# All low parts of the tail's weight blocks on GpSimd

## The diff under test

The table that assigns the low parts of the tail's 34 half blocks is replaced. Before, eight of its letters were V: the second halves of blocks 16, 17, 19, 21, 25 and 27 and both halves of 18. All are P now. Order, buffers and loads stay. The waits of TensorE follow `splits_lo`.

```diff
-TAIL_LO = "PV PV VV PV PP PV PP PP PP PV PP PV PP PP PP PP PP".split()
+TAIL_LO = ["PP"] * 17
```

## What the kernel has to compute

```python
def layer_ab(x, norm_g, w_in, rel_bias, f_bias, w_out):
    proj = rms_norm(x, norm_g) @ w_in
    ...
    y = jnp.concatenate([ya, yb], axis=-1) * jax.nn.silu(gate)
    return x + y @ w_out

def layer_c(x, norm_g, w_in, sinks, w_out):
    q, k, v, gate = split_cols(rms_norm(x, norm_g) @ w_in, [W_QC, W_KVC, W_KVC, W_QC])
    ...
    y = sliding_window_sink_gqa(rope(q), rope(k), v, sinks) * jax.nn.silu(gate)
    return x + y @ w_out
```

## The kernel as it stood

| what | before |
|---|---|
| median of 3 runs | 471.08 us (469.51 to 476.86) |
| profiled execution | 466.66 us, span 464.9 us |
| TensorE busy | 393.8 us (85%) |
| VectorE busy | 314.7 us (68%) |
| ScalarE busy | 224.4 us (48%) |
| GpSimd busy | 181.5 us (39%) |
| chain that ended last | PE 54%, DVE 22%, DMA 8%, issue 7%, ACT 6% |
| GpSimd's low part of one half block, mean | 2.4 to 2.5 us (45 + 11 passes) |

### Profiler output for the unedited kernel

One profiled execution on the slowest core, in us unless ns is written; L12 is line 12 of the kernel. 1 busy time (PEld: TensorE's weight loads), 2 busy tenths in 40 slices (PEclk: granted clock), 3 DMA queues, 4 the chain that ended last, 5 costly groups with the idle time before them and its releaser, 6 DMA issues.

```text
span 464.9 us, 7186 instructions; the slowest of 8 cores (461.4 to 464.9 us)
## 1 busy us (share of the span) xinstructions
PE 393.8 (85%) x2650; PEld 366.1 (79%) x2650; DVE 314.7 (68%) x681; ACT 224.4 (48%) x415; POOL 181.5 (39%) x138
## 2 busy tenths in 40 slices
PE   0675999779998999996999999896879996878883
PEld 0675987769997999996889999896767786767772
DVE  4648935837775776665344775666875797889795
ACT  4614555146543346443325644344652756556743
POOL 0543546144002739304124400273390296554460
PEclk9979799999999999999999999999898999988898
DMA  7930040071103241004205202325970568521001
GB/s 226 322 105 1 1 151 31 29 229 62 47 3 124 91 152 49 19 3 179 92 0 182 87 6 82 74 79 165 234 252 1 189 230 307 181 91 67 27 0 45
DMA packets 15106, 48.95 MB, mean 105 GB/s; under 512 B 1744, under 2 KB 3792, under 8 KB 15072
## 3 DMA queue, kind: packets, MB, share of 16 engines
q1 hardware_dynamic: 14768, 48.31, 31.8%
q10 hardware_dynamic: 304, 0.19, 0.2%
HBM read 47.93 MB, written 0.56 MB: 104 GB/s over the span
## 4 chain that ended last, share of the span: by engine, by line
PE 54%; DVE 22%; DMA 8%; issue 7%; ACT 6%; SPq 1%; POOL 1%; DVEq 0%; ACTq 0%; POOLq 0%
PE J L686 37%; PE T L945 6%; PE S L993 4%; PE PV L1014 4%; DMA X<-in_x_own 4%; DVE KX L763 2%; DVE ssum L864 2%; DMA WVFRAW<-in_w_first 2%; DVE QD L783 1%; DMA BIAS_B<-cum_forget 1%; DVE rinv L1266 1%; PE PV L1026 1%; DVE W L630 1%; DVE hT L872 1%; DVE QD L777 1%
## 5 line engine op out<-in xcount | busy, mean ns | idle before, releaser
L630 POOL TENSOR_TENSOR W<-WRAW,W 128x1024 fp32r<-128x1024 f32 x45 | 112.4, 2515 | 126.6 <-ACT W L625 126.1
L686 PE MATMUL J<-W,hT 128*128 128x256 f32 x912 | 124.5, 291 | 1.5 <-DVE X L800 1.1
L686 PEld LDWEIGHTS J<-W,hT 128*128 128x128 f32 x912 | 116.0, 196 | 2.1 <-DVE X L800 1.3
L686 PE MATMUL J<-hT,W 128*128 128x512 f32 (+2 forms) x576 | 103.5, 340 | 0.0
L686 PEld LDWEIGHTS J<-hT,W 128*128 128x128 f32 x576 | 92.8, 196 | 7.6
L950 ACT ACTIVATE PT<-T 128x512 fp32r<-128x512 f32 (+1 forms) x72 | 33.7, 512 | 68.3 <-PE T L945 68.3
L625 ACT ACTIVATE W<-WRAW 128x1024 fp32r<-128x1024 f32 x48 | 49.1, 1051 | 0.4
L719 ACT ACTIVATE KX<-KT 64x512 fp32r<-64x512 f32 (+1 forms) x32 | 18.0, 563 | 54.8 <-DVE KT L759 54.6
L954 DVE TENSOR_TENSOR PT<-T,PT 128x512 fp32r<-128x512 f32 (+1 forms) x72 | 39.0, 579 | 6.8 <-ACT PT L950 6.5
L763 DVE TENSOR_TENSOR KX<-KT,KX 64x512 fp32r<-64x512 f32 (+1 forms) x32 | 28.5, 890 | 19.5 <-ACT KX L719 19.3
L686 PE MATMUL J<-WR,yT 128*128 128x512 f32 x144 | 39.3, 420 | 0.3 <-DVE yT L954 0.3
(11 more groups left out here) (143 smaller groups left out, 545.5 us busy)
## 6 DMA issues: line engine op xcount, KB each, us to landing
WRAW<-in_w_in SPq DMA_DIRECT2D x48, 512.0 KB, 5.2
WRRAW<-in_w_out SPq DMA_DIRECT2D x16, 512.0 KB, 4.9
xt<-in_xt SPq DMA_DIRECT2D x8, 512.0 KB, 15.7
BIAS_B<-cum_forget SPq DMA_DIRECT2D x8, 512.0 KB, 4.9
HK<-in_ext_bias SPq DMA_DIRECT2D x8, 192.0 KB, 4.2
WVFRAW<-in_w_first SPq DMA_DIRECT2D x2, 528.0 KB, 8.5
X<-in_x_own SPq DMA_DIRECT2D x1, 1024.0 KB, 16.4
HKS<-in_ext_bias SPq DMA_DIRECT2D x1, 768.0 KB, 11.3
```

The lines of the kernel that those rows point to most:

```text
L630: eng.tensor_tensor(parts[LO], raw, parts[HI].bitcast(F32), ALU.subtract)\
L686: mm = nc.tensor.matmul(J[gr.g % 3][:, 0:width(gr)], lhsT, rhs, start=(m == 0), stop=(m == per - 1))
```

## Measured

The edit cost 0.94% of the run time.

The changed kernel takes 474.71 us (median of 4 runs, 474.26 to 476.52), against 470.29 us for the kernel before on the same chip: a ratio of 1.0094, 95% interval 1.0048 to 1.0141. It is slower by about 4.4 us, within 2%. The profiled execution took 474.31 us. Some executions here fell into a slower state of the chip, whatever the kernel; ratios are taken from the others alone, so they differ a little from the quotients of the medians given beside them, which take in all runs.

What follows compares the result with a forecast made beforehand. TensorE, working in order, was taken to set the pace around the change. 3.1 us lost at block 18 and some 2.7 gained in layer 1 gave +0.4 us; forecast 471.5 us, no change, range 466.5 to 477.

Steps and rivals of the forecast that it cites:

- costly place: First output-projection block: GpSimd's passes for blocks 17 and 18 come behind bias tiles, so TensorE's nine products end six us later.
- The term for block 18: First output projection: nine products end near 345.8 us, transposes come near 350.4 instead of 347.28; 3.1 us lost.
- The wait of 3.16 us for yT: First output projection: TensorE's later wait, behind a 3.2 us remainder on VectorE, goes because that remainder is gone.
- The term for layer 1: Layer 1: GpSimd has room, and removing VectorE's three remainders ends TensorE's waits; some 2.7 us gained.
- The wait of 1.1 us for YT: Layer 1, at 376.28 us: TensorE's wait ends once VectorE's remainder is gone; 1.1 us of the gain.
- The 1.2 us before the first scores: Layer 1, before 409.13 us: about 1.2 of TensorE's 2.91 us wait ends with VectorE's remainders gone.
- The rival way to slower: GpSimd's queue falls further behind at block 18, longer passes cancel layer 1's gains: some 9 us; over-2%-slower chance 0.08.

## Looking back

### Why the forecast of no change held, and its sum did not

**The cause.** The changed kernel is slower by 0.94% (474.71 against 470.29 us) because GpSimd, which works in order, makes the low parts of block 18 and of the half before it too late: behind a bias tile that waits for a table by DMA, and behind two more tiles. TensorE needs them in the first output projection and stands idle, on the profiled core for 2.66, 3.95 and 0.66 us. Two runs show it from both sides. With only these three half blocks moved the loss is all there (ratio 1.0092, interval 1.0057 to 1.0127). With all eight on GpSimd, but block 17's half taken ahead of the tile that waits for the table and block 18 right behind that tile, the kernel is faster than before (0.9897, 0.9835 to 0.9959). An earlier load of the table was not tried.

In the mean of the eight cores, TensorE's stage from the first products of that projection to the start of its fourth part (a part is nine products here) took 20.0 us instead of 13.6, with 5.6 us of waits for GpSimd where there had been none. It also began 2.1 us earlier (329.3 against 331.4 us; one execution of each kernel, so this is not shown to be the change's work). So the fourth part came 4.3 us later, and the cores' end 4.1 us later (467.50 against 463.45).

**No change within 2%, 466.5 to 477 us: held.** The measured time lies in the range, and the forecast's costly place was the right one. But the forecast's sum was +0.4 us and the measured difference is about +4.4 us; both terms, a loss at block 18 and a gain in layer 1, were mis-sized, in the same direction. That the forecast held is owed to the width of its range: 3.2 of the 5.5 us between 471.5 and its upper end were used.

**The term for block 18: 3.1 us forecast, 6.1 measured on the profiled core.** (By its own figures, six us lost less a wait of 3.16 that goes, the term was nearer 2.8.) It set the end of the nine delayed products at 345.8 us; they ended near 347.6. It let the following transposes come at 350.4; they came at 353.35. The wait of 3.16 us for yT did go, as forecast. The fourth part, right behind these transposes, came 5.8 us later on this core and 4.3 in the mean of the eight. Two things were left out. The table was read at 334.5 us on this core, not at 333.3 as in the trace of before, and every step behind it is tied to that. And TensorE's clock fell. The stretches of 5 us, kernel before and then kernel after (busy us and instruction counts of TensorE, its weight loads, VectorE, ScalarE and GpSimd, then granted clock, DMA share, GB/s):

```profile
335.00:340.00 5.00, 5.00 (x31) 4.33 (x30) 4.86 (x11) 3.65 (x7) 4.64 (x9) 1.00 0.99 324
340.00:345.00 5.00, 4.12 (x24) 3.42 (x24) 2.37 (x4) 3.47 (x5) 4.80 (x5) 1.00 0.96 343
345.00:350.00 5.00, 2.72 (x12) 2.10 (x12) 4.86 (x11) 1.74 (x4) 4.04 (x2) 0.88 0.14 55
```

```profile
335.00:340.00 5.00, 2.20 (x9) 1.15 (x6) 2.28 (x8) 4.19 (x7) 4.62 (x9) 0.75 1.03 368
340.00:345.00 5.00, 1.19 (x3) 0.83 (x3) 0.00 (x0) 1.28 (x2) 4.80 (x6) 0.50 1.01 298
345.00:350.00 5.00, 4.34 (x15) 3.44 (x14) 1.21 (x3) 0.98 (x2) 4.80 (x7) 0.50 0.28 114
```

TensorE was busy for 2.20 and 1.19 us of two stretches, and from 340 to 350 us it was granted half speed, 1.2 of 2.4 GHz. Three products then took 1.65 us, where three took 0.95 us at full speed in another run; six transposes took 1.49 us instead of 0.96, and the next nine products 3.31 instead of 2.29. The last three products, the transposes and those nine make some 2.2 us. GpSimd's last pass ended 1.1 us later than forecast (346.1 against 345.0). Together that is the difference between 350.4 and 353.35, to within half a microsecond. The granted clock fell on every core: its mean over the stage is 0.70 to 0.84, against 0.86 to 1.00 before and 1.00 on every core in the two runs without the loss (all but block 18 moved, and all moved with the three taken sooner).

The forecast also took one core's trace for the whole, and the delayed chain begins at a DMA's landing that differs by 10 us between the cores. In the profiled execution the four cores that got the table last are the four longest (468.0 to 472.5 us; the four others 463.1 to 465.5). But the loss is not one of the slowest core alone, since the mean of the cores rose as much. With the three half blocks moved alone, too, the mean over cores and runs is 469.4 us against 465.3 before.

**The term for layer 1: 2.7 us of gain forecast, 0.3 measured.** It expected TensorE's waits for VectorE there to go with VectorE's three remainders. The stage from the first transposes of the normalized rows to the first scores took 39.19 us before and 38.90 after, mean of eight cores; with only these three remainders moved 38.96. The forecast counted the 3.4 us of such a remainder as work. Most of it was a wait for a GpSimd pass to end: with GpSimd idle the same operation took 1.2 us. When the remainder goes, the wait stays and falls on the next VectorE operation with two inputs in SBUF. VectorE's timeline at one and the same place, with GpSimd's, kernel before:

```profile
393.97 0.42 DVE L1163 TENSOR_TENSOR QR<-QR,QS 128x256 f32<-128x256 f32 x1
394.32 3.39 DVE L630 TENSOR_TENSOR W<-WRAW,W 128x1024 fp32r<-128x1024 f32 x1
397.63 0.68 DVE L954 TENSOR_TENSOR hT<-T,hT 128x512 fp32r<-128x512 f32 x1
...
394.18 2.45 POOL L630 TENSOR_TENSOR W<-WRAW,W 128x1024 fp32r<-128x1024 f32 x1 [0.31 <-ACT W L625]
```

and kernel after:

```profile
398.74 2.52 DVE L1163 TENSOR_TENSOR QR<-QR,QS 128x256 f32<-128x256 f32 x1
401.19 1.27 DVE L954 TENSOR_TENSOR hT<-T,hT 128x512 fp32r<-128x512 f32 x2
...
396.26 16.68 POOL L630 TENSOR_TENSOR W<-WRAW,W 128x1024 fp32r<-128x1024 f32 x7 [3.42 <-ACT W L625]
```

GpSimd's seven passes follow one another, 2.4 us each. The rotary addition (QR) takes 2.52 us where it took 0.42; it begins at 398.74, soon after a pass does, and ends 0.3 us after that pass (400.98). So 2.1 us of the 3.4 came back under another name. The Trainium skill (SBUF — State Buffer, "Who interferes with whom") says that a VectorE instruction with two SBUF inputs contends with a GpSimd instruction that reads SBUF, that the ports which they share are an exclusive lock, and that the order of issue decides which of the two blocks. The trace agrees: 0.42 us alone, 2.52 us beside a pass of 2.4 us.

The same thing ate one of the gains that were forecast there. The wait of 1.1 us for YT is gone on all eight cores. But a rotary addition ahead of VectorE's next sum for X now falls into a GpSimd pass and takes 2.0 us instead of 0.4 on all eight, and TensorE's wait for X grew from 1.1 to 2.6 us. With only layer 1's three remainders moved both show too (2.0 us; 2.0 to 2.6 us). The 1.2 us before the first scores did not come either: TensorE's wait there was 2.91 us and is 3.03 on the profiled core. Kernel before, then kernel after:

```profile
380.61 0.42 DVE L1163 TENSOR_TENSOR QR<-QR,QS 128x256 f32<-128x256 f32 x1
386.63 3.13 PE L686 MATMUL J<-W,hT 128*128 128x256 f32 x24 [1.07 <-DVE X L800]
```

```profile
383.81 2.04 DVE L1163 TENSOR_TENSOR QR<-QR,QS 128x256 f32<-128x256 f32 x1
391.38 4.62 PE L686 MATMUL J<-W,hT 128*128 128x256 f32 x24 [2.62 <-DVE X L800]
```

**The rival way to slower, 480 us:** its first half, GpSimd's queue falling further behind at block 18, is what happened; its second half, GpSimd's passes stretching VectorE's operations in layer 1, happened too, but only used up a gain. Moving layer 1's remainders alone cost nothing (473.44 against 474.23 us, ratio 0.9961, 0.9911 to 1.0011).

**What the forecast did not see:** the other moves are a gain. With block 18 alone left on VectorE the kernel is faster by 0.9% (469.19 against 474.23 us; ratio 0.9910, 0.9873 to 0.9948). Of this the first output projection shows 1.6 us in the profiled executions (12.0 against 13.6 us from its first products to its fourth part, mean of eight cores). Its fourth part starts 3.8 us after its third on every core, against 4.6 to 7.3 us before, where on the profiled core a 3.2 us remainder stood ahead of yT on VectorE. Where the rest of the 0.9%, some 4 us, comes from stays open. In the changed kernel nothing of it shows: the fourth part follows the table's first reader by 19.2 us (14.3 before, mean of the cores), so what TensorE gains ahead of it is spent waiting.

### What to carry to other kernels

When work moves to another engine's queue, ask first what it will stand behind there: here a bias tile that waits for a DMA, and two more tiles behind it, made an otherwise good move into a loss, and changing the order on that engine alone turned +0.9% into −1.0%. Where two engines block each other, the long duration of an operation is partly a wait, and moving that operation hands the wait to its successor; count the duration it has when the other engine is idle. Look at all cores, and at more than one execution, before the trace of one core sets the size of a term: the same delay was 5.8 us on the profiled core and 4.3 in the mean of the eight.

### What the runs showed of the hardware that was not expected

A VectorE addition of 128x256 ran 2.52 us beside a GpSimd pass of 2.4 us and 0.42 us without one. The blocking goes the other way too: in the kernel with all but block 18 moved, GpSimd's 0.40 us copy and 0.83 us addition of a bias tile took 1.40 and 1.80 us on core 3 while VectorE made the remainder (2.79 and 1.22 us for its two halves):

```profile
338.38 1.40 POOL L1121 COPY BIAS_A<-farc 128x256 f32<-128x256 f32 x1
339.74 1.80 POOL L1128 TENSOR_TENSOR BIAS_A<-SMALL,HKS 128x384 f32<-128x384 f32 x1
```

An idle stretch of TensorE is also paid after it: with 7.3 us of waits for GpSimd between 335 and 346 us on the profiled core of the changed kernel, the granted clock was 0.50 from 340 to 350 us, and the products and transposes there took some 2.2 us more than at full speed.
